# Retention values as seven block products, turned token-major afterwards, on one Trainium2 core

### Which function is being tuned?

```python
def retention_mixer(z, state, pos, gn_g):
    q = z[..., :qd].reshape(B, T, RET_HEADS, RET_DK)            # 256 a head
    k = z[..., qd:2 * qd].reshape(B, T, RET_HEADS, RET_DK)
    v = z[..., 2 * qd:2 * qd + vd].reshape(B, T, RET_HEADS, RET_DV)   # 512 a head
    g = z[..., 2 * qd + vd:2 * qd + 2 * vd]
    q = rotary(q, pos)
    k = rotary(k, pos) * (RET_DK ** -0.5)
    o, s_new = retention_scan(q, k, v, state, log_g)
    ...
def step(s, qkv):                                               # of retention_scan
    scores = jnp.einsum('blhd,bmhd->bhlm', qc, kc) * decay[None]
    o_intra = jnp.einsum('bhlm,bmhe->blhe', scores, vc)
    o_cross = jnp.einsum('blhd,bhde->blhe', qc, s) * inner[None, :, :, None]
    s_new = full[None, :, None, None] * s + jnp.einsum('blhd,blhe->bhde', kc * tail[None, :, :, None], vc)
```

### What does the change do?

Each head's values go through `block_in`, as the gates and the queries and keys do: the weights stand in the block layout, GpSimd makes their sums (12 chunks instead of 8), and the result lands feature-major in `vT`. Eight transposes turn it token-major. The decode values are spread over four groups of rows by 16 matmuls with the identity instead of the fold. The scores move from bank 4 to bank 6, and the block products of the values use banks 4 to 7. The state quads and their VectorE updates take new places: quad 0 after the fourth product, 1 after the fifth, 2 after the sixth, 3 after the scores. For head 0 VectorE makes the sums of token blocks ahead of the rotation.

```diff
-RIN_BLOCKS = (2, 3, 5, 6, 8, 9, 11, 12)
+RIN_BLOCKS = tuple(range(1, 13))
...
-            return [v3(bank[b][:, 0:T], 2) for b in ((0, 1, 7, 4) if c % 3 == 2 else (0, 1, 2, 3))]
+            return [v3(bank[b][:, 0:T], 2) for b in ((0, 1, 2, 3), (4, 5, 6, 7), (0, 1, 7, 4))[c % 3]]
...
-            def values(h):
-
-                w = v3(landed(pe, ("rin", 3 * h + 1)), KD)
-                if h:
-                    pe.wait_ge(S("d_odec"), h)
+            def value_begins(h):
+
+                def begins(what):
+                    if h and what == "top":
+                        pe.wait_ge(S("d_odec"), h)
+                    elif h and what == "side":
+                        pe.wait_ge(S("r_head"), h)
+                    elif h and what == "fifth":
+                        pe.wait_ge(S("d_ocr"), h)
+                return begins
+
+            def turn_values(h, b):
+
+                for e in range(4):
+                    mm = pe.transpose(bank[5 - b][:, e * P:(e + 1) * P], vT[:, e, b * P:(b + 1) * P], C("ident"))
+                mm.then_inc(S("r_vturn"), 1)
+
+            def keys_and_scores(h):
+
+                c = 3 * h + 1
+                pe.wait_ge(S("roped"), h + 1)
+                pe.wait_ge(S("mixing"), rin_mixed("c22", c))
                 for b in range(2):
-                    if h and b:
-                        pe.wait_ge(S("r_head"), h)
-                    for k in range(KD):
-                        mm = pe.matmul(bank[4 + b][:, :], hT[:, k, b * P:(b + 1) * P], w[:, k, :],
-                                       start=(k == 0), stop=(k == KD - 1))
-                        if k == KD - 1:
-                            mm.then_inc(S("rin_sum"), 1)
-                        if h and (b, k) in QUAD_AFTER:
-                            state_quad(h - 1, QUAD_AFTER[(b, k)])
-                for k in range(KD):
-                    g = slice(32 * (k % 4), 32 * (k % 4) + 32)
-                    mm = pe.matmul(bank[6][g, :], hT[:, k, dec_t], w[:, k, :], start=(k < 4), stop=(k >= 4),
-                                   skip_group_check=True)
-                mm.then_inc(S("rin_sum"), 2)
...
+                pe.wait_ge(S("mixing"), rin_mixed("c21", c))
+                turn_values(h, 0)
...
                 mm.then_inc(S("r_scores"), 1)
+                pe.wait_ge(S("mixing"), rin_mixed("c12", c))
+                turn_values(h, 1)
                 if h:
                     state_quad(h - 1, 3)
...
-                pe.wait_ge(S("r_vpart"), h + 1)
-                pe.matmul(bank[6][:, :], C("fold"), ocr, start=True, stop=True).then_inc(S("r_vfold"), 1)
+                pe.wait_ge(S("r_vtok"), 2 * h + 2)
+                for e in range(4):
+                    for j in range(4):
+                        mm = pe.matmul(bank[4][32 * j:32 * j + 32, e * P:(e + 1) * P], vT[:, e, dec_t], C("ident"),
+                                       start=True, stop=True, skip_group_check=True)
+                mm.then_inc(S("r_vspread"), 1)
...
-            QUAD_AFTER = {(0, 7): 0, (1, 3): 1, (1, 7): 2}
...
             for h in range(H):
-                values(h)
+                if h:
+                    block_in(3 * h + 1, value_begins(h), lambda: state_quad(h - 1, 0), lambda n: state_quad(h - 1, 1 + n))
+                else:
+                    block_in(1, value_begins(0), lambda: None)
                 keys_and_scores(h)
...
             for h in range(H):
                 rope(h)
                 if h:
-                    for n in range(4):
-                        states_out(h - 1, n)
+                    dve.wait_ge(S("mixer_stored"), 32 + 16 * h)
+                    dve.wait_ge(S("r_oturn"), 2 * h)
+                first_outputs(3 * h + 1)
+                if h:
+                    states_out(h - 1, 0)
+                later_outputs(3 * h + 1)
+                if h:
+                    states_out(h - 1, 1)
+                last_output(3 * h + 1)
+                if h:
+                    states_out(h - 1, 2)
                 dve.wait_ge(S("r_kturn"), h + 1)
...
+                if h:
+                    states_out(h - 1, 3)
                 dve.wait_ge(S("r_dec"), h + 1)
...
-            pool.wait_ge(S("mixing"), RIN_FIRST + 4)
+            wait_used(pool, RING[AT[("held", 0)] - R])
+            pool.wait_ge(S("sumsq"), SUMS["mix1"] + 1)
             for h in range(H):
-                pool.wait_ge(S("roped"), h + 1)
+                block_sums(3 * h + 1)
+                last_sum(3 * h + 1)
                 block_sums(3 * h + 2)
                 last_sum(3 * h + 2)
```

More of the change, by code:

```diff
@@ L213, in build @@
         early = v3(ar(CATO + 2048, KD * T), KD)
+        vT = v3(ar(HM1, 4 * T), 4)
         cosr, sinr = ar(SQO + 1184, T), ar(SQO + 1472, T)
@@ L455, in block_banks, with block_out @@
         def block_banks(c):
-            return [v3(bank[b][:, 0:T], 2) for b in ((0, 1, 7, 4) if c % 3 == 2 else (0, 1, 2, 3))]
+            return [v3(bank[b][:, 0:T], 2) for b in ((0, 1, 2, 3), (4, 5, 6, 7), (0, 1, 7, 4))[c % 3]]
+        def block_out(c):
+            return vT if c % 3 == 1 else zr
         def cin_quarter(c, q):
@@ L1249, in begins @@
                     elif what == "fifth":
-                        pe.wait_ge(S("r_st"), h + 1)
-                        pe.wait_ge(S("r_std"), h + 1)
+                        pe.wait_ge(S("r_vdec"), h + 1)
                 return begins
@@ L1290, in keys_and_scores @@
+            def turn_values(h, b):
[6 more added lines that the diff above has]
+                pe.wait_ge(S("mixing"), rin_mixed("c22", c))
+                for b in range(2):
                     for dt in range(2):
-                        mm = pe.transpose(bank[7][:, (2 * c + dt) * P:(2 * c + dt + 1) * P],
-                                          kTh[:, dt, c * P:(c + 1) * P], C("ident"))
+                        mm = pe.transpose(bank[7][:, (2 * b + dt) * P:(2 * b + dt + 1) * P],
+                                          kTh[:, dt, b * P:(b + 1) * P], C("ident"))
@@ L1293, in keys_and_scores @@
                 mm.then_inc(S("r_kturn"), 1)
-                pe.wait_ge(S("r_vtok"), 2 * h + 1)
+                pe.wait_ge(S("mixing"), rin_mixed("c21", c))
+                turn_values(h, 0)
                 for dt in range(2):
-                    pe.matmul(bank[4][:, 0:2 * P], kTh[:, dt, 0:P], qTh[:, dt, 0:2 * P], start=(dt == 0),
+                    pe.matmul(bank[6][:, 0:2 * P], kTh[:, dt, 0:P], qTh[:, dt, 0:2 * P], start=(dt == 0),
                               stop=(dt == 1))
                 for dt in range(2):
-                    pe.matmul(bank[4][:, 2 * P:3 * P], kTh[:, dt, P:2 * P], qTh[:, dt, P:2 * P], start=(dt == 0),
+                    pe.matmul(bank[6][:, 2 * P:3 * P], kTh[:, dt, P:2 * P], qTh[:, dt, P:2 * P], start=(dt == 0),
@@ L1302, in keys_and_scores @@
                 for dt in range(2):
-                    mm = pe.matmul(bank[4][g, 3 * P:3 * P + TD], kTh[:, dt, dec_t], qTh[:, dt, dec_t],
+                    mm = pe.matmul(bank[6][g, 3 * P:3 * P + TD], kTh[:, dt, dec_t], qTh[:, dt, dec_t],
                                    start=(dt == 0), stop=(dt == 1), skip_group_check=True)
                 mm.then_inc(S("r_scores"), 1)
+                pe.wait_ge(S("mixing"), rin_mixed("c12", c))
+                turn_values(h, 1)
                 if h:
                     state_quad(h - 1, 3)
-                pe.wait_ge(S("r_vtok"), 2 * h + 2)
+                pe.wait_ge(S("r_vtok"), 2 * h + 1)
                 for dt in range(2):
@@ L1329, in retention @@
                 pe.matmul(bank[5][:, :], ST[:, 0:P], vtok[:, 0, :], start=True, stop=True).then_inc(S("r_o"), 1)
-                pe.wait_ge(S("r_vdec"), h + 1)
+                pe.wait_ge(S("r_std"), h + 1)
                 for c in range(2):
@@ L1620, in _ @@
                 c = 3 * h + 1
+                keep(c, "p1")
+                keep(c, "u2")
+                keep(c, "p5")
                 for q in range(2):
[L1622 to L1625, removed]
+                    act.wait_ge(S("r_vturn"), 2 * h + q + 1)
+                    act.activation(vtok[:, q, :], bank[5 - q][:, :], ACT.Copy).then_inc(S("r_vtok"), 1)
                 if h:
                     store_state(h - 1, 0)
-                act.wait_ge(S("r_vfold"), h + 1)
-                act.activation(vdec, bank[6][:, :], ACT.Copy).then_inc(S("r_vdec"), 1)
+                act.wait_ge(S("r_vspread"), h + 1)
+                act.activation(vdec, bank[4][:, :], ACT.Copy).then_inc(S("r_vdec"), 1)
                 c = 3 * h + 2
@@ L2205, in first_outputs @@
                 dve.wait_ge(S("kept"), rin_kept("p1", c))
-                dve.tensor_tensor(zr[:, 0:2, 0:half_t], kept_r, side, ALU.add).then_inc(S("mixing"), 1)
+                dve.tensor_tensor(block_out(c)[:, 0:2, 0:half_t], kept_r, side, ALU.add).then_inc(S("mixing"), 1)
                 dve.wait_ge(S("rin_sum"), rin_count(c, 4))
@@ L2215, in later_outputs @@
                 dve.wait_ge(S("mixing"), rin_mixed("u3", c))
```

(18 more changed lines are left out.)

### What did one profiled run look like?

The page is one execution under the profiler, slowest core; times in us unless marked ns, Lnnn a source line. Parts: engine busy times, 40 slices in busy tenths (PEclk is TensorE's granted clock), DMA queues, the critical chain, the costliest instruction groups (busy, mean ns, idle before and its releaser), DMA issues.

```text
span 1157.5 us, 17239 instructions
## 1 busy us (share of the span) xinstructions
PE 1100.7 (95%) x7334; PEld 750.3 (65%) x7334; DVE 510.1 (44%) x1089; ACT 172.3 (15%) x410; POOL 154.0 (13%) x103
## 2 busy tenths in 40 slices
PE   8999999999999999979999999999999999987885
PEld 6589997987574545435767657576699755433342
DVE  5446665633213232345444545545465333322234
ACT  2001113013101111020201112020200131100002
POOL 0000001510000000002432324340055100000000
PEclk9999999998999999989999999999999989999998
DMA  9973339835999999969436656487997369999993
GB/s 362 429 273 146 147 146 392 344 146 219 369 429 424 427 426 427 426 270 399 192 154 255 272 208 256 186 332 291 409 422 304 144 270 430 424 427 429 426 427 149
DMA packets 29904, 364.81 MB, mean 315 GB/s; under 512 B 3472, under 2 KB 3616, under 8 KB 7296
## 3 DMA queue, kind: packets, MB, share of 16 engines
q1 hardware_dynamic: 26928, 339.86, 71.4%
q10 hardware_dynamic: 1712, 19.17, 4.0%
q0 software_dynamic: 1184, 4.63, 1.0%
HBM read 339.32 MB, written 24.32 MB: 314 GB/s over the span
## 4 chain that ended last, share of the span: by engine, by line
PE 85%; DMA 13%; DVE 1%; issue 1%; ACT 0%; SPq 0%; DVEq 0%
DMA ring<-in_gu 10%; PE bank L1198 10%; PE bank L725 10%; PE bank L1134 9%; PE bank L910 7%; PE bank L1272 5%; PE bank L624 5%; PE bank L618 4%; PE bank L921 4%; PE bank L882 4%; PE bank L953 3%; DMA ring<-in_dn 3%; PE bank L766 3%; PE bank L1107 3%; PE bank L1191 2%; PE bank L683 1%
## 5 line engine op out<-in xcount | busy, mean ns | idle before, releaser
L910 PE MATMUL bank<-ring,arena 128*32 128x512 f32 x888 | 107.5, 619 | 27.3 <-DMA ring<-in_gu 27.3
L725 PE MATMUL bank<-arena,ring 128*128 128x144 f32 x896 | 110.4, 286 | 1.3 <-issue 1.3
L725 PEld LDWEIGHTS bank<-arena,ring 128*128 128x128 f32 x896 | 110.0, 190 | 1.5 <-issue 1.5
L910 PEld LDWEIGHTS bank<-ring,arena 128*32 128x32 f32 x888 | 28.0, 112 | 97.0 <-issue 67.8
L1933 DVE TENSOR_TENSOR xT<-xT,bank 128x288 f32<-128x288 f32 x128 | 58.2, 455 | 39.2 <-PE bank L953 35.6
L953 PE MATMUL bank<-arena 128*128 128x288 f32 x256 | 70.2, 417 | 3.2 <-issue 2.8
L953 PEld LDWEIGHTS bank<-arena 128*128 128x128 f32 x256 | 46.5, 192 | 27.3 <-issue 11.2
L1198 PEld LDWEIGHTS bank<-ring 128*128 128x128 f32 x448 | 56.2, 190 | 6.0 <-issue 6.0
L882 PE MATMUL bank<-arena 128*128 128x256 f32 x256 | 60.0, 388 | 0.0
L2400 POOL TENSOR_TENSOR ring<-ring 128x1024 f32<-128x1024 f32 x8 | 18.9, 2359 | 307.1 <-DVE arena L2260 307.1
L1198 PE MATMUL bank<-ring 128*128 128x144 f32 x448 | 58.2, 287 | 0.0
(11 more groups left out here) (329 smaller groups left out, 1589.6 us busy)
## 6 DMA issues: line engine op xcount, KB each, us to landing
ring<-in_gu SPq DMA_DIRECT2D x55, 2048.0 KB, 21.6
ring<-in_dn SPq DMA_DIRECT2D x28, 2048.0 KB, 20.2
ring<-in_rin SPq DMA_DIRECT2D x14, 2048.0 KB, 13.4
ring<-in_cin SPq DMA_DIRECT2D x8, 2048.0 KB, 27.3
ring<-in_kc SPq DMA_DIRECT2D x8, 2048.0 KB, 10.1
ring<-in_vc SPq DMA_DIRECT2D x8, 2048.0 KB, 9.5
ring<-in_st SPq DMA_DIRECT2D x8, 2048.0 KB, 8.2
out_rs<-ring ACTq DMA_DIRECT2D x8, 2048.0 KB, 7.1
```

What stands on the lines that cost most here:

```text
L725: mm = pe.matmul(out[:, o, :], w[:, o, k, :], x[:, k, :], start=(first and o == 0 and k == 0), stop=(k == 3), skip_group_check=True)
L910: mm = pe.matmul(bank[2][32 * e:32 * e + 32, :], xt[:, k, 32 * e:32 * e + 32], w[2 * e + kk], start=(k == 0), stop=(k == KD - 1), skip_gro ...
```

### How long did it take before?

| | |
|---|---|
| time, median of 3 | 1158.29 us (1157.0 to 1161.25) |
| span of the profiled execution | 1157.5 us |
| TensorE matmuls busy | 1100.7 us (95%) |
| VectorE busy | 510.1 us (44%) |
| ScalarE busy | 172.3 us (15%) |
| GpSimd busy | 154.0 us (13%) |
| TensorE busy in 533 to 585 us (head 0) | 52.00 of 52.00 us, granted clock 1.00 |
| TensorE busy in 585 to 640 us (head 1 up to its gates) | 55.00 of 55.00 us, granted clock 1.00 |
| VectorE busy in 585 to 640 us | 28.33 us |
| GpSimd busy in 585 to 640 us | 17.12 us |
| one VectorE output add of 128x288 | 0.46 us |
| GpSimd sums of one chunk (128x1024 once, 128x512 six times) | 2.3 us and 1.27 us each |

### What was expected?

The prediction took TensorE, without idle time in the retention stage, as the bound, so new waits count in full. Waits of +6.9 us less 2.8 us saved work gave about +4 us: 1162 us, between 1155.5 and 1167.

### What happened to the run time?

Slower: a run takes 2.8% more time than it did.

The changed kernel took 1192.82 us (1190.96 to 1194.19, 4 runs) beside 1158.59 us of the kernel before: a ratio of 1.0283, 95% interval 1.0256 to 1.0310. It is 34 us slower where +4 us was forecast. The spans of the profiled executions are 1192.2 and 1157.5 us.

The account below looks back on a forecast made before the run.

Parts of the forecast that it names:

- The count of TensorE's work: Retention stage, TensorE per head: 17.1 us replaced by about 16.4 us, 0.7 us less per head, 2.8 us in all.
- The wait at the third quad: Heads 1 to 3, after product six: 3.4 us where the quad needs 1.1, so TensorE stands 2.3 us per head, 6.9 us.
- GpSimd's sums: GpSimd's 9.8 us of weight sums per block were said to fit in its idle time; no cost was added.
- The other groups of updates: VectorE's state updates other than the second group: said to hide behind a product or the scores, with no wait added.
- The way to the other side: Third quad's wait hidden because the second group's updates run ahead of the add: only saved work left, 1155.5 us; faster by over 0.5%: 0.06.

### Why was the prediction wrong?

The main cause of the 34 us is not the new projection but what stands beside it on the other engines. Two things cost it, in about equal parts: GpSimd's new sums of weight blocks, which ran beside VectorE instructions whose inputs are both in SBUF (the on-chip memory that the two engines share) and held them up, and the order of VectorE's state updates, which stood behind output adds that TensorE did not need yet. With GpSimd's sums held back until VectorE had made the token blocks and, in each head, finished the rotation, the kernel went from 1192.8 to 1172.3 us. With the state updates issued ahead of the output adds alone it took 1173.6 us, and with both edits 1159.1 us, a ratio to the kernel before of 0.9995 (0.9979 to 1.0011). The kernel before took 1160.25 us beside these three and 1158.59 us beside the changed kernel.

The single gains, 20.6 and 19.2 us, add up to 39.8, more than the 33.7 us of both together, for the most part because the clock ties the two causes to each other. With the sums held back, the order of the updates cost 3.0, 6.1 and 4.7 us in heads 1 to 3 (gates to gates, against the kernel with both edits), 13.8 us and not 19: the third quad waited as before, but TensorE's clock stayed up in head 1 and fell later in head 3.

- **The count of TensorE's work: right.** The forecast held that seven products, eight turns and sixteen spreading matmuls would cost 0.7 us a head less than what they replace. With both causes taken away a head took 63.96 us instead of 64.2, and 0.5 us of another wait was still in it: 0.8 us.
- **The wait at the third quad: mechanism right, size too small.** The forecast had TensorE wait there for state updates that VectorE issues only after the add of the sixth product, and put this at 2.3 us a head. At full clock it measured 2.9 us (head 1, with the sums held back). The forecast gave the last of four matmuls 0.3 us, a quarter of the quad's 1.07; but the four of a quad overlap (one matmul of 512 columns took 1.04 us by itself), and the next product began 1.1 us after the last update (611.42 and 612.53). In the changed kernel it was 3.9 us, since the clock had begun to fall.
- **The clock: not in the sum.** The forecast assumed that a wait costs its own length. Behind the third quad the granted clock was 0.50 (1.2 GHz instead of 2.4), and the seventh product took 4.0 us instead of 2.0, the turns behind it 0.4 us more. So the order of the updates cost 3.9 + 2.0 + 0.4 = 6.3 us a head, 19 us in three heads, where 6.9 us was forecast; changing the order alone gave back 19.2 us. After the 5.1 us wait at the start of head 0 the first two products took 5.7 us instead of 4.0, and the sixth product of head 1 took 3.9 us.
- **GpSimd's sums: the step that failed.** The forecast said that 9.8 us of sums per block fit in GpSimd's idle time, and put nothing into its sum for them. They do fit, but it did not ask what VectorE executes then. Before, GpSimd waited for the end of the rotation; the changed kernel dropped that wait. VectorE's instructions with both inputs in SBUF then ended only after the sum that ran beside them: the normalised activations of head 0 took 9.5 instead of 3.0 us, and TensorE waited 5.1 us for them; in head 1 the end of the rotation took 7.8 us (605.98 to 613.76) instead of the 1.9 us of three steps and the last two small instructions alone, so the first updates were late and the second quad took 6.2 us instead of 1.07; in heads 2 and 3 it took 3.0 us.
- **The other groups of updates: one was not hidden.** The forecast had the other groups hide behind a product or the scores. With both edits the second quad still took 1.6 us instead of 1.07 in each of heads 1 to 3: its updates take 2.5 us and the fifth product only 2.0.
- **The share of each.** By the timeline, the sums cost about 5.1 + 1.7 at the start of head 0, 5.1 + 1.9 in head 1 and 2.0 in heads 2 and 3 each: 17.8 us, of which the 0.5 us a head of the second quad, 1.5 us, stays when the sums are held back. The order of the updates costs 19 us, the saved work gives back 3 us. That makes 34 us. Against the +4 us of the forecast, the sums make 17.8 us of the miss, and the clock with the undersized wait 12.
- **The way to the other side** (the updates run ahead of the add, 1155.5 us) did not come: the engine works in program order. With that wait taken away by the order the kernel still took 1173.6 us, and with the sums held back too it was level with the kernel before: of the 3 us of saved work, the second quad took 1.5 us, and 1.8 us went into waits of TensorE in head 0 for sums that now came late.
- **What stays open.** The matmuls ahead of head 0, which the change does not touch, ended 1.6 us later in the changed kernel's profile, with a granted clock of 0.91 over 515 to 535 us against 1.00. The profile with both edits had 0.91 there as well and its span is not longer than that of the kernel before. The cause of the difference stays open.

### What carries over to other kernels?

Before work is moved to an idle GpSimd, lay its window over VectorE's timeline and list the VectorE instructions whose inputs are both in SBUF: each of them can grow to about the length of the GpSimd instruction that it meets. Where a matmul waits for an update of an in-order engine, order that engine by who waits for it on the critical engine, not by the order of the data. A forecast of a wait of TensorE needs a second term, the work behind it at half clock: here a wait of 2.9 us at full clock cost 6.3 us where the clock fell.

### What did the runs show of the hardware?

- VectorE with two SBUF inputs, 128x288: 0.46 us alone, 1.41 us beside a 128x512 GpSimd sum, 2.49 us beside one of 128x1024. The sums grew little, from 1.27 to 1.49 us and from 2.36 to 2.56 us. A 128x32 instruction, 0.2 us alone, took 1.2 us on average.
- The same wait at the third quad (1.2 us of recorded idle time, then four matmuls each held by its update) left the next product at 2.1 us in one head, at a granted clock of 1.00, and made it 4.0 us in the next, at 0.50, in one execution of one kernel. In the changed kernel TensorE was recorded as 3.60 us busy in 3.60 us while its clock fell to 0.72. In these runs the recorded idle time does not tell whether the clock falls.
- Four matmuls of 32 rows and 512 columns took 1.07 us together, and 1.1 us passed from the update that released the last of them to the start of the next product.
